# Memory cells of an mLSTM layer with the tokens on the partitions

### What does this kernel compute?

```python
s = jnp.einsum('bhtk,bhsk->bhts', qb, kb) * jnp.exp(d_intra - m_t[..., None])
num = (w_inter[..., None] * jnp.einsum('bhtk,bhkv->bhtv', qb, C)
       + jnp.einsum('bhts,bhsv->bhtv', s, vb))
den = w_inter * jnp.einsum('bhtk,bhk->bht', qb, n) + jnp.sum(s, axis=-1)
h = num / jnp.maximum(jnp.abs(den), jnp.exp(-m_t))[..., None]
...
C_new = g_state[..., None, None] * C + jnp.einsum('bhsk,bhsv->bhkv', kw, vb)
n_new = g_state[..., None] * n + jnp.sum(kw, axis=2)
...
h = h * lax.rsqrt(jnp.mean(h * h, axis=-1, keepdims=True) + RMS_EPS)
h = h.reshape(B, T, D_MODEL) * g_mh.astype(f32)
```

### What does the change do?

The cell's numerator is formed with the tokens on the partitions: the decay-weighted scores (`prob`) and the queries (`qw_seq`) are the stationary operand, and the values with their column of ones (`v_tok`, 257 columns) or the states with the normaliser as column 257 (`C0`) move. The denominator comes out as column 257, so that it, its floor, its inverse and the norm's factor are 128x3 values, one per token (`per_tok`); the result is scaled per token (`h_tok`), turned back on TensorE, and ScalarE writes `hn` with the norm's weight. The tables of a head come from DRAM by one DMA to all partitions, instead of by a matmul with ones. The sum of the prompt's state (`Cp`) moves from `cell_norm` to `cell_num`.

```diff
-        rows = cell("rows", [H, 2 * T + TS])
-        rows_h = cell("rows_h", [H, 2 * T + TS])
-        C0 = cell("C0", [P, B, DV])
+        rows = cell("rows", [H, 2 * T + 2 * TS])
+        table = cell("table", [P, T + TS])
+        C0 = cell("C0", [P, B, DV + 1])
         qw_seq = cell("qw_seq", [P, B, TS])
-        inter = cell("inter", [2 * TS, DV])
-        qn = cell("qn", [P, TS])
         g_state = cell("g_state", [P, B])
-        hq = cell("hq", [P, 2, T])
+        h_tok = cell("h_tok", [P, 3, DV])
+        floor_tok = cell("floor_tok", [P, 3, H])
+        per_tok = cell("per_tok", [P, 8, 3])
         Cn_prm = cell("Cn_prm", [P, DV + B + 1])
         c_tok = cell("c_tok", [P, 3, H])
         gr_tok = cell("gr_tok", [P, 3, H])
-        tC = cell("tC", [P, 2, T])
+        n_old = cell("n_old", [P, B])
         n0T = cell("n0T", [P, B * H])
         n_new = cell("n_new", [P, B * H + H])
...
+        table_mem = nc.dram_tensor("table_mem", [H, T + TS], F32).ap()
...
+            def fetch_table(h):
+                pool.dma_start(table[:, :], table_mem[bass.ds(h, 1), :].broadcast_to([P, T + TS])).then_inc(table_in, 16)
+
+            pool.wait_ge(row_act, 3)
+            pool.dma_start(table_mem[:, :], rows[:, 0:T + TS]).then_inc(table_out, 16)
+            pool.wait_ge(table_out, 16)
+            fetch_table(0)
+
             def states(h, last):
+                if not last:
+                    pool.wait_ge(qw_ready, h + 1)
+                    fetch_table(h + 1)
                 pool.wait_ge(C_new, h * B + B)
...
-                s.activation(rows[:, T + TS:2 * T + TS], m_row[:, :], ACT.Exp, scale=-1.0)
+                s.activation(rows[:, T + TS:2 * T + TS // 2], m_row[:, 0:T - TS // 2], ACT.Exp, scale=-1.0)
+                s.activation(rows[:, 2 * T + 3 * TS // 2:2 * T + 2 * TS], m_row[:, T - TS // 2:T], ACT.Exp, scale=-1.0)
...
-            def cell_den(h):
-                act.wait_ge(inter_done, h + 1)
-                s.activation(inter[:, :], PS[0:2 * TS, 6, 0:DV], ACT.Copy).then_inc(inter_ready, 1)
-                act.wait_ge(den_done, h + 1)
-                s.activation(root[:, :], PS[:, 6, 0:T], ACT.Abs).then_inc(den_abs, 1)
-                act.wait_ge(hq_ready, h + 1)
-                s.activation(sq[:, 0, :, :], hq[:, :, :], ACT.Square).then_inc(hq_sq, 1)
-
-            def cell_norm(h):
-                act.wait_ge(hq_sum, h + 1)
-                s.activation(root[:, :], PS[:, 6, 0:T], ACT.Ln, bias=eps[:, 0:1], scale=1.0 / DV).then_inc(hq_ln, 1)
-                act.wait_ge(hq_ln, h + 1)
-                s.activation(root[:, :], root[:, :], ACT.Exp, scale=-0.5).then_inc(hq_rs, 1)
+            def cell_squares(h):
+                for i in range(3):
+                    act.wait_ge(num_done, 3 * h + (i + 1))
+                    last = s.activation(h_tok[:, i, :], PS[:, 4 + i, 0:DV], ACT.Square, accum_out=per_tok[:, 0, i:i + 1])
+                last.then_inc(num_sq, 1)
+
+            def cell_scale(h):
+                act.wait_ge(h_var, h + 1)
+                s.activation(per_tok[:, 5, :], per_tok[:, 4, :], ACT.Ln, bias=eps[:, 0:1], scale=1.0 / DV).then_inc(h_ln, 1)
+                act.wait_ge(h_ln, h + 1)
+                s.activation(per_tok[:, 6, :], per_tok[:, 5, :], ACT.Exp, scale=-0.5).then_inc(h_rs, 1)
+                act.wait_ge(h_scale, h + 1)
+                s.activation(h_tok[:, 0, :], PS[:, 4, 0:DV], ACT.Copy, scale=per_tok[:, 7, 0:1])
+                s.activation(h_tok[:, 2, :], PS[:, 6, 0:DV], ACT.Copy, scale=per_tok[:, 7, 2:3]).then_inc(h_act, 1)
                 act.wait_ge(Cp_done, h + 1)
-                s.activation(Cn_prm[:, :], PS[:, 4, 0:DV + B + 1], ACT.Copy).then_inc(Cp_read, 1)
+                s.activation(Cn_prm[:, :], PS[:, 7, 0:DV + B + 1], ACT.Copy).then_inc(Cp_read, 1)
+
+            def cell_out(h):
+                act.wait_ge(h_turned, h + 1)
+                for i in range(2):
+                    last = s.activation(hn[:, h * 2 + i, :], PS[:, 4 + i, 0:T], ACT.Copy, scale=vec("g_mh", h * 2 + i))
+                last.then_inc(hn_ready, 1)
...
-            def head_out(h):
+            def qk_out(h):
 
                 fence()
-                v.tensor_scalar(rows_h[:, :], rows[:, :], ident[0:H, bass.ds(h, 1)], None, ALU.mult).then_inc(head_rows, 1)
-
...
-                dve.wait_ge(tables, h + 1)
+                dve.wait_ge(table_in, h * 16 + 16)
+                if not isinstance(h, int) or h:
+                    dve.wait_ge(C_new, h * B)
+                dve.wait_ge(banks_read, h + (ph["qkv"].group0 + 1))
...
-                v.tensor_tensor(qw, by_seq(qT[:, TP:T]), by_seq(PS[:, 6, T:T + TS]), ALU.mult).then_inc(qw_ready, 1)
-                dve.wait_ge(qw_ready, h + 1)
-                n_head = n0T[:, :].rearrange("p (b h) -> p h b", b=B)[:, bass.ds(h, 1), :].rearrange("p h b -> p (h b)")
-                v.tensor_tensor(by_seq(qn[:, :]), qw,
-                                n_head.rearrange("p (b t) -> p b t", t=1).broadcast_to([P, B, L]), ALU.mult).then_inc(qn_ready, 1)
+                v.tensor_tensor(qw, by_seq(qT[:, TP:T]), by_seq(table[:, T:T + TS]), ALU.mult).then_inc(qw_ready, 1)
+                n_head = n0T[:, :].rearrange("p (b h) -> p b h", b=B)[:, :, bass.ds(h, 1)]
+                v.tensor_copy(C0[:, :, DV:DV + 1], n_head).then_inc(n_placed, 1)
...
             def cell_den(h):
-                dve.wait_ge(den_abs, h + 1)
-                v.tensor_tensor(tC[:, 0, :], root[:, :], PS[:, 7, 0:T], ALU.max).then_inc(den_max, 1)
+                dve.wait_ge(num_done, 3 * h + 3)
+                dve.wait_ge(num_sq, h + 1)
+                floor = floor_tok[:, :, bass.ds(h, 1)]
+                col3 = lambda n: per_tok[:, n, :].rearrange("p (t a) -> p t a", a=1)
+                den = PS[:, 4:7, DV:DV + 1]
+                v.scalar_tensor_tensor(out=col3(1), in0=den, scalar=-1.0, in1=floor, op0=ALU.mult, op1=ALU.max).then_inc(den_neg, 1)
+                dve.wait_ge(den_neg, h + 1)
+                v.tensor_tensor(col3(1), den, col3(1), ALU.max).then_inc(den_max, 1)
                 dve.wait_ge(den_max, h + 1)
-                v.reciprocal(tC[:, 1, :], tC[:, 0, :]).then_inc(den_inv, 1)
+                v.reciprocal(per_tok[:, 2, :], per_tok[:, 1, :]).then_inc(den_inv, 1)
                 dve.wait_ge(den_inv, h + 1)
-                dve.wait_ge(num_done, h + 1)
-                v.tensor_tensor(hq[:, :, :], PS[:, 4:6, 0:T], wide(tC[:, 1, :]), ALU.mult).then_inc(hq_ready, 1)
-
-            def cell_squares(h):
-                dve.wait_ge(hq_sq, h + 1)
-                v.tensor_tensor(sq[:, 1, 0, :], sq[:, 0, 0, :], sq[:, 0, 1, :], ALU.add).then_inc(hq_add, 1)
+                v.tensor_tensor(per_tok[:, 3, :], per_tok[:, 0, :], per_tok[:, 2, :], ALU.mult).then_inc(h_part, 1)
+                dve.wait_ge(h_part, h + 1)
+                v.tensor_tensor(per_tok[:, 4, :], per_tok[:, 3, :], per_tok[:, 2, :], ALU.mult).then_inc(h_var, 1)
+
+            def cell_scale(h):
+                dve.wait_ge(h_rs, h + 1)
+                v.tensor_tensor(per_tok[:, 7, :], per_tok[:, 6, :], per_tok[:, 2, :], ALU.mult).then_inc(h_scale, 1)
+                dve.wait_ge(h_scale, h + 1)
+                v.tensor_scalar(h_tok[:, 1, :], PS[:, 5, 0:DV], per_tok[:, 7, 1:2], None, ALU.mult).then_inc(h_dve, 1)
 
             def cell_norm(h):
-                dve.wait_ge(hq_rs, h + 1)
-                for i in range(2):
-                    last = v.scalar_tensor_tensor(out=hn[:, h * 2 + i, :], in0=hq[:, i, :],
-                                                  scalar=vec("g_mh", h * 2 + i), in1=root[:, :], op0=ALU.mult, op1=ALU.mult)
...
                 return {1: [lambda: cell_top(h)], 3: [lambda: cell_den(h)],
-                        4: [lambda: cell_squares(h), lambda: cell_state(h, 0), lambda: cell_state(h, 1)],
-                        5: [lambda: cell_norm(h)], 6: [lambda: cell_state(h, 2)],
-                        7: [lambda: cell_state(h, 3)] + ([] if last else [
-                            lambda: qk_out(h + 1), lambda: head_out(h + 1), lambda: v_out(h + 1)])}
+                        4: [lambda: cell_scale(h)],
+                        5: [lambda: cell_state(h, 0), lambda: cell_state(h, 1), lambda: cell_norm(h)], 6: [lambda: cell_state(h, 2)],
+                        7: [lambda: cell_state(h, 3)] + ([] if last else [lambda: qk_out(h + 1), lambda: v_out(h + 1)])}
...
@@ -1764,12 +1789,13 @@
                     for t in range(3):
                         n = P if t < 2 else TS
                         turn(PS[0:n, 5, k0 + t * H:k0 + (t + 1) * H], src[:, t * P:t * P + n], ident[0:H, 0:H])
+                for t in range(3):
+                    at_ = T + TS + t * P
+                    turn(PS[:, 5, 6 * H + B * H + t * H:6 * H + B * H + (t + 1) * H], rows[:, at_:at_ + P], ident[0:H, 0:H])
...
-                pe.wait_ge(head_rows, h + 1)
```

(136 more changed lines are left out.)

4 lines of the change are left out of this document (1 added, 3 removed).

### What does the profiler show before the change?

The page is one execution under the profiler, slowest core; times in us unless marked ns, Lnnn a source line. Parts: engine busy times, 40 slices in busy tenths (PEclk is TensorE's granted clock), DMA queues, the critical chain, the costliest instruction groups (busy, mean ns, idle before and its releaser), DMA issues.

```text
span 2979.0 us, 49169 instructions
## 1 busy us (share of the span) xinstructions
PE 2917.0 (98%) x18572; PEld 2759.1 (93%) x18572; DVE 1552.6 (52%) x2013; ACT 1078.2 (36%) x1270; POOL 79.3 (3%) x117
## 2 busy tenths in 40 slices
PE   8999799999999999999999999999999999999998
PEld 5777699999999999999788889999999999999997
DVE  2999846544433344444765554547444433444444
ACT  3224444333333333333433333435333333333333
POOL 3111000000000000000000000000000000000000
PEclk9999999999999999999999999999999999999999
DMA  6433244444444444444244554443444444444442
GB/s 181 126 121 120 85 143 131 146 150 150 150 149 148 148 149 147 153 150 141 89 149 131 155 172 145 134 154 121 156 148 149 151 150 150 148 148 148 150 150 95
DMA packets 374565, 423.32 MB, mean 142 GB/s; under 512 B 27034, under 2 KB 302210, under 8 KB 374114
## 3 DMA queue, kind: packets, MB, share of 16 engines
q1 hardware_dynamic: 367776, 399.61, 42.3%
q0 software_dynamic: 5744, 22.21, 2.4%
q10 hardware_dynamic: 960, 0.38, 0.1%
HBM read 409.22 MB, written 14.31 MB: 142 GB/s over the span
## 4 chain that ended last, share of the span: by engine, by line
PE 92%; DVE 5%; issue 1%; ACT 1%; DMA 0%; ACTq 0%; DVEq 0%
PE PS L1521 27%; PE PS L1522 26%; PE PS L1523 26%; PE PS L1519 8%; DVE branch L1075 1%; PE PS L1560 1%; DVE branch L1103 1%; DVE lo L945 1%; PE PS L1803 1%; DVE C L1449 0%; PE PS L1796 0%; ACT sq L733 0%; DVE branch L1156 0%; DVE x L1159 0%; PE PS L1821 0%
## 5 line engine op out<-in xcount | busy, mean ns | idle before, releaser
L945 DVE TENSOR_TENSOR lo<-raw,hi 128x1024 fp32r<-128x1024 f32 x688 | 841.7, 1225 | 1135.2 <-ACT hi L574 1134.8
L1521 PE MATMUL PS<-xh,hi 128*128 128x320 f32 x4096 | 1277.8, 312 | 28.3 <-issue 14.3
L1523 PE MATMUL PS<-xh,lo 128*128 128x320 f32 x4096 | 1270.5, 310 | 0.0
L1522 PE MATMUL PS<-xl,hi 128*128 128x320 f32 x4096 | 1270.3, 310 | 0.0
L574 ACT ACTIVATE hi<-raw 128x1024 fp32r<-128x1024 f32 x688 | 724.8, 1057 | 1162.2 <-PE PS L1523 1158.9
L1521 PEld LDWEIGHTS PS<-xh,hi 128*128 128x128 f32 x4096 | 772.1, 189 | 45.9 <-issue 30.2
L1522 PEld LDWEIGHTS PS<-xl,hi 128*128 128x128 f32 x4096 | 772.1, 189 | 0.0
L1523 PEld LDWEIGHTS PS<-xh,lo 128*128 128x128 f32 x4096 | 771.6, 188 | 0.0
L1523 PE MATMUL PS<-hh,lo 128*128 128x320 f32 x1408 | 435.8, 310 | 0.0
L1522 PE MATMUL PS<-hl,hi 128*128 128x320 f32 x1408 | 435.8, 310 | 0.0
L1521 PE MATMUL PS<-hh,hi 128*128 128x320 f32 x1408 | 435.7, 309 | 0.0
(11 more groups left out here) (291 smaller groups left out, 1317.2 us busy)
## 6 DMA issues: line engine op xcount, KB each, us to landing
raw<-in_ffn_w_gate SPq DMA_DIRECT2D x352, 256.0 KB, 2.8
raw<-in_ffn_w_up SPq DMA_DIRECT2D x352, 256.0 KB, 3.0
raw<-in_ffn_w_down SPq DMA_DIRECT2D x352, 256.0 KB, 3.2
raw<-in_conv_w_pw SPq DMA_DIRECT2D x192, 256.0 KB, 2.9
raw<-in_mlstm_w_v SPq DMA_DIRECT2D x64, 256.0 KB, 3.3
raw<-in_mlstm_w_out SPq DMA_DIRECT2D x64, 256.0 KB, 3.2
raw<-in_mlstm_w_q SPq DMA_DIRECT2D x64, 128.0 KB, 2.3
raw<-in_mlstm_w_k SPq DMA_DIRECT2D x64, 128.0 KB, 2.7
```

The costliest lines, as they stand in the source:

```text
L945: v.tensor_tensor(lo[:, slot, :, :], raw[:, slot, :, :], hi[:, slot, :, :].bitcast(F32), ALU.subtract).then_inc(lo_done, 1)
L1521: mm(out, hi[:, slot, kk, cols], rhs_hi[:, k, :], start=begin, stop=False, skip_group_check=True)
L1522: mm(out, hi[:, slot, kk, cols], rhs_lo[:, k, :], start=False, stop=False, skip_group_check=True)
L1523: ins = mm(out, lo[:, slot, kk, cols], rhs_hi[:, k, :], start=False, stop=end, skip_group_check=True)
```

### What were the times without the change?

| what | before |
|---|---|
| time, median of 3 runs (us) | 2980.19 (2978.99 to 2982.47) |
| the profiled execution: span (us) | 2979.0 |
| TensorE matmul busy | 2917.0 us, 98% |
| VectorE busy | 1552.6 us, 52% |
| ScalarE busy | 1078.2 us, 36% |
| GpSimd busy | 79.3 us, 3% |
| DMA queues, share of 16 engines | 42.3% and 2.4% |
| chain that ended last | PE 92%, DVE 5%, issue 1%, ACT 1% |

### Did it help?

Faster: a run takes 0.91% less time than it did.

| what | before | after |
|---|---|---|
| time, median of 4 runs (us) | 2980.11 | 2953.61 (2952.24 to 2955.57) |
| ratio, 95% interval | | 0.9909 (0.9897 to 0.9922) |
| the profiled execution: span (us) | 2979.0 | 2951.3 (its own time 2952.76) |
| TensorE matmul busy (us) | 2917.0 | 2884.9 |
| VectorE busy (us) | 1552.6 | 1521.7 |

What follows compares the result with a forecast made beforehand. The prediction took TensorE to bound the kernel where the change acts. From 2980 us it took 29 us, 3.6 us a head over eight, and added 4 us given back: 2955 us, within 2947 to 2967 us.

Steps and rivals of the forecast that it cites:

- The bound: In a head, TensorE is busy for all but about 0.1 us, so time taken off it comes off the end.
- The gain per head: On TensorE in each head's cell: 8.4 us removed, 4.8 us added, leaving 3.6 us, 29 us over eight heads.
- The table's matmul: On TensorE in each head: removing the matmul that makes the table saves 0.84 us.
- the way back: On TensorE in each head: two folds, 0.59 us, and four turns estimated at no more than that again.
- the tokens' and states' matmuls: Added on TensorE per head: three token matmuls of 257 columns, 1.3 us, and ten half-height ones, 2.35 us.
- the prompt's state sum: In each head's cell: moving this sum changes nothing.
- What is given back at head 0: At head 0: about 3 us lost once waiting for its table, and under 1 us for three more small turns.
- two transfers in a row: Ahead of head 0's table: two transfers at 3.6 us each, 7.2 us, starting when gate rows are done at 1471.94 us.
- The rival, a late turn back: Every head: small dependent steps end some 4 us late for TensorE, costing 32 us, about 2987 us; slower by over 0.2%: 0.03.
- Two units of weights: Between `cell_num` and `cell_norm`: about 7 us of TensorE work should cover VectorE's and ScalarE's chain.

### Why was the prediction right?

**The main cause** of the 26.5 us is TensorE's instruction stream in the eight heads of the cell: each head is 4.1 us shorter (38.85 against 42.95 us). The numerator and the denominator take 3.77 us of TensorE with the tokens on the partitions, against 7.06 us, and the table needs no matmul. That TensorE's time there sets the end is shown: with eight useless matmuls of 257 columns added per head, 3.66 us by their starts, each later head became 3.66 us longer and the kernel 31.7 us slower, at 2985.26 us. With the tables alone made by a matmul again the kernel took 2957.61 us, so the tokens' form made most of the gain, 22 us by the medians, and the tables by DMA some 4; between the two profiled executions the tables are worth only 1.7 us.

**The bound.** The prediction said that a head's cell is a block of extra matmuls between the weight units, and that time taken off TensorE there comes off the end. That was right: the eight useless matmuls came back in full.

**The gain per head, forecast as 3.6 us, was a little small; it was 4.1.** The table's matmul was worth 1.03 us and not its own 0.84: with the tables alone made by a matmul again, a head became longer by that. And 0.36 us is a wait that the sum had left out: at the start of each group TensorE waited for VectorE's `qT`. The change shortened what VectorE does ahead of `qT` twice, by moving `hn` (1.0 us) to ScalarE and by moving four state updates behind the split of a weight unit (1.2 us). Undoing either one changed nothing (2953.55 and 2952.72 us); undoing both brought 0.36 us a head back and took 2956.77 us. So the wait was there to be seen in the chain before, which passed through VectorE at each group's end, and the prediction read over it. It had gone by busy time, in which all but 0.1 us of a head is busy; but a weight matmul is listed with 0.31 us while the next one starts 0.15 us later, and so busy time covers most of such a wait. What is left of the 4.1 us, 2.7, is the tokens' form with the way back (the turns and folds that bring the result to features on the partitions), and is what was forecast for it (3.6 less 0.84). Within it, errors went both ways: the way back cost 0.78 us and not the 1.2 allowed, the tokens' and states' matmuls 3.77 us and not 3.65, and the prompt's state sum, whose move was to change nothing, 1.38 us in its new place against 1.19.

**What is given back at head 0, forecast as 4 us, was too small; it was 6.4.** The prediction took two transfers in a row, the store of the tables and the fetch of head 0's, at 3.6 us each. The fetch took 3.3 us, but the store 6.9: the table landed at 1482.46 us, 3.3 us later than the sum had it, and TensorE stood 7.41 us instead of the 3 that were forecast. The store had waited behind a small one on the same queue: with the two small stores of the stabilisers issued behind it, it landed in 1.7 us, the stand was 0.61 us, and the kernel took 2946.56 us. After the stand of 7.41 us TensorE ran at a granted clock of 0.51 for 2.9 us, which the sum didn't have either. The two misses, some 4 us too little gain and 2.4 us too little loss, partly cancel. Further, the sum had no term for the clock ahead of head 0, which in the profiled executions was 0.79 before and 1.00 after (1462 to 1470 us) and worth 1.1 us. So that 2955 us came so close to 2953.61 is in part luck; its terms were less good than that.

The Trainium skill, "DMA: Bandwidth & Descriptors", section "Queues, rings and completion order", says, where it describes the queues of SyncE and ScalarE, that each DMA engine takes the descriptors of a ring (its part of a queue) in order, and that a DMA's completion signal lands only after every earlier write of that DMA engine. The queue here is GpSimd's, and its order shows the same: the 12 KB store landed in 6.9 us behind the 7.2 us one, and in 1.7 us ahead of it.

**The rival, a late turn back, did not come.** ScalarE's and VectorE's chain from the last numerator to the scaled result ended about 3 us ahead of TensorE's turn back, and not the 4 us behind it that would have cost 32 us. In a head in the middle, ScalarE's last scaling is this row of the kernel after (start us, us):

```profile
1575.04 0.47 ACT L910 ACTIVATE h_tok<-PS,per_tok 128x256 f32<-128x256 f32 x1
```

TensorE turned the result at 1578.45. In no head did TensorE wait there. Two units of weights, about 7.1 us, were cover enough.

### What carries over to other kernels?

Where one engine is 98% busy and the chain stays on it, add up the starts of its own instructions, block by block; then look for the points where the chain leaves that engine, for each is a wait that a change can remove or bring back. Two changes that each leave a slack unused can together use it up, so undo them together before a cause is dropped. Issue a new transfer that something waits for ahead of small stores of single elements on its queue: here the order alone was worth 7 us.

### What did the runs show that was not expected?

A store of 0.2 KB took 7.2 us to land, and one of 12 KB on the same queue 1.7 us when it was issued ahead of the small ones. The first has 64 values of 4 bytes, written in transposed order (`b h -> h b`), so that no two neighbours of a row lie side by side in DRAM. The Trainium skill, "DMA: Bandwidth & Descriptors", section "Rules for kernel authors", says that a strided last dimension becomes one descriptor per element. How much of the 7.2 us is due to that, no run here shows.

TensorE's granted clock after a stand. The stretches of the kernel after around head 0 (us; busy us and instructions of TensorE; clock; DMA share, GB/s):

```profile
1462.00:1479.00 17.00, 15.83 (x113) 1.00 0.12 31
1479.00:1486.70 7.70, 0.31 (x3) 0.74 0.16 44
1486.70:1489.60 2.90, 2.88 (x8) 0.51 0.23 66
1489.60:1500.00 10.40, 10.40 (x71) 1.00 0.47 141
```

And of the kernel before:

```profile
1460.90:1466.00 5.10, 5.10 (x24) 0.67 0.01 3
...
1474.00:1482.00 8.00, 6.78 (x24) 0.61 0.22 66
```

After the stand of 7.41 us the clock was 0.51, the lower level of 1.2 GHz, for 2.9 us, and the token matmuls took twice their time. The kernel before paid at two other places: behind a stand of 3.57 us (0.67, in part at the lower level) and around one of 1.38 us (0.61). The kernel after had the same 3.57 us stand ahead of 1460.67 us and ran at 1.00 behind it. So the clock behind one and the same stand can be low in one execution and full in another. In the eight profiles of this case, of the kernel before, the kernel after and six edits of it, all with this stand, the granted clock between 1462 and 1470 us was 0.63 to 0.85; in the kernel after alone it was 1.00. The Trainium skill, "TensorE: Matmul & The Clock Gate", section "What's actually happening", says that the clock has just two levels, half and full. The values of 0.51 and 1.00 agree; those between are means over a stretch.
